# Hybrid encoder layer on eight cores: first tile read in float32, second tile's x projected inside the mixer, 21 weight pieces cast straight into slots

## The chip, the cores and the metric

The kernel runs on the 8 cores of one Trainium2 chip; each core takes one of 8 prompt streams and one of 8 running streams, and none talks to another. The metric is the device time in microseconds of the slowest core.

## The reference

One encoder layer, for a prompt of 4096 frames and a sample of 64 frames per core, with width 1024:

```python
proj = x @ w_in                                   # z | x,B,C | dt | q | k | v
xbc  = silu(causal_conv4(x_B_C, conv_hist))       # width-4 depthwise convolution
y    = ssd_scan(xs, softplus(dt), -exp(a_log), B, C, state) + d_skip * xs
y    = gated_rms_norm(y, z, ssm_norm_w)           # 8 heads x 64, state 128
o    = window_attention(q, k, v)                  # 8 heads, 2 KV heads, window 128, sinks, ALiBi
h    = LN1(alpha * x + [y ; o] @ w_out)
out  = LN2(alpha * h + (silu(h @ w_gate) * (h @ w_up)) @ w_down)   # d_ff 2816
```

The last convolution rows, the scan's state and the last window of k and v are returned too.

## The kernel before

The rows of x go in tiles: tile 0 is the sample (64 rows, one block), tiles 1 to 8 are 512 prompt rows each, in four blocks of 128. Each tile is projected (z, q, k, v, dt, x with B and C), convolved, mixed (scan and attention, block by block), multiplied by w_out, normalised, and then run through gate/up and down. Tiles are software-pipelined: the mixer of tile t runs on the engines between the down steps of tile t-1, and the convolutions of tile t between the gate/up steps of t-1. Tiles 0 and 1 run together, with no down steps to fill the mixer; there `warm` (L647) issues spare matmuls (5 ahead of `mt`, 3 of `ya`, 4 of `st`, 10 of `dtb`).

One list, `ORDER`, holds all stages as (stage, tile, index), and each of the five engine programs walks it, issuing its part: TensorE multiplies, ScalarE and VectorE share the copies out of the eight PSUM banks, GpSimd does small normalisation steps and the affine of LayerNorm. `dense` gives projections one of four banks in turn, `two` a pair of banks from three pairs.

The weights are 43 float32 pieces `wp[w]` of 128 x 2048 (z 0-1, q 2-3, k and v 4, x with B and C 5-8, gate and up in turn 9-30, down 31-42, three for each quarter of the output columns). They are needed in bf16 by every tile, through a ring of 6 slots (`slots`), piece after piece in the list `LOADS`: projections of tile 1, projections of tile 2, gate/up/down of tile 1, projections of tile 3, and so on. A cast during a transfer is issued from GpSimd's queue:

- The nine projection pieces of tile 1 are cast into the slots (L524), and SP's queue stores them to a bf16 scratch `wscr` (L468).
- The other 34 are converted from `wp` to `wscr` (L502): 22 during the first projections, 12 around gate/up of tile 1. SP (L464) loads them from there into slots; six pieces are loaded through GpSimd's queue (L532).
- w_out is cast into SBUF (L557).

x comes twice: cast to bf16 through GpSimd's queue into `xb` (L537), for TensorE's transposes (L666), and as float32 through SP's queue into `hb` (L475), for the residual. `hb` has two sets of four; tile 2 uses set 0. `decay`, `MT` and the projected x share `pre_ld`, and `PT`, `xdte` and `xsD` of the mixer share `xT`; so tile 2 can be transposed only after mixer 1, and its x projected only after that.

The first projections in `ORDER` run x piece by piece for tiles 0 and 1, each followed by its convolutions (VectorE, L1201; ScalarE taps L1000 and SiLU L1007), then k, v, dt, q, z. The second projections run z, q, k, v, dt, x, between the last steps of mixer 1 and the transposes of h (L858), which need ScalarE's normalised rows (L1084). Gate/up is L879 (L891 for the sample), down L911 (L913 for the sample).

Of the kernel before, what the change touches and what calls it, by code (L numbers as in the profile page):

```python
# [23 lines left out]
FIRST = (5, 6, 7, 8, 4, 2, 3, 0, 1)  # L24
# [14 lines left out]
def build(NP=32):  # L39
# [44 lines left out]
    with es:  # L84
# [35 lines left out]
        xb_s, UZ_s, kT_s = sample(1024), sample(512), sample(2, 256)  # L120
# [56 lines left out]

        def ix(t, b):

            return b if t else 4  # L180
# [20 lines left out]
        def decay_of(t):  # L201
            return decay if t else decay_s

        def MT_of(t, par):
            return MT[par] if t else MT_s
# [41 lines left out]
        d_conv = [sem(f"d_conv{i}") for i in range(15)]  # L247
        d_first = [sem(f"d_first{i}") for i in range(P_G)]
        d_store = [sem(f"d_store{i}") for i in range(P_G)]
        d_xbs, d_xs, d_ys, d_rows = sem("d_xbs"), sem("d_xs"), sem("d_ys"), sem("d_rows")  # L250
        d_slot = [sem(f"d_slot{i}") for i in range(RING)]
        d_xb = [sem(f"d_xb{i}") for i in range(4)]
# [30 lines left out]
        def projections(t):  # L283
            out = [("kvh", t, 0)]
            for st, n in (("z", 2), ("q", 2), ("k", 1), ("v", 1), ("dt", 1), ("kvo", 1), ("hal", 1), ("x", 4)):
                if st != "kvo" or t == LAST:
                    out += [(st, t, i) for i in range(n)]
            return out

        def first_projections():  # L290

            out = [("kvh", 1, 0), ("hal", 0, 0), ("hal", 1, 0)]
            before_ = []
            for i in range(4):
                out += [("x", 0, i), ("x", 1, i)]
                for u in (0, 1):
                    for c in (2 * i, 2 * i + 1):
                        out += [("cv", u, c)] + [("cs",) + p for p in before_]
                        before_ = [(u, c)]
            out += [("halo", 0, 0), ("halo", 1, 0)] + [("cs",) + p for p in before_]  # L300
            for st, n in (("k", 1), ("v", 1), ("dt", 1), ("kvo", 1), ("q", 2), ("z", 2)):
                for i in range(n):
                    out += [(st, u, i) for u in (0, 1) if (st, u) not in (("kvo", 1), ("dt", 0))]
                if st == "dt":
                    out.append(("ini", 0, 0))
            return out
# [4 lines left out]
        ORDER = [("xb", 0, 0), ("xb", 1, 0), ("xt", 0, 0)] + [("xt", 1, c) for c in range(4)]  # L311
        left = []
        for t in range(1, NT + 1):
# [15 lines left out]
            ORDER += interleave(proj[:-1], side, 1) + proj[-1:] if proj else side  # L329
# [11 lines left out]
            if t + 1 < NT:  # L341
# [4 lines left out]
            xts = [("xt", t + 1, c) for c in range(4)] if t + 1 < NT else []  # L346
            if t < NT:
# [7 lines left out]
                queue = list(dn)  # L355
                for item in main:
# [31 lines left out]
        LOADS, load_no, slot_sum = [], {}, []  # L388
        for it in range(1, NT + 1):
            for t, ws in ((it, range(P_G) if it > 1 else FIRST), (it - 1, range(P_G, NPC))):  # L390
                if 1 <= t < NT:
                    for w in ws:
                        n = load_no[(t, w)] = len(LOADS)
                        LOADS.append((t, w))
                        slot_sum.append((slot_sum[n - RING] if n >= RING else 0) + 16 * (n >= P_G + RING))

        def group(w):

            return ((w - P_G) // 2, 2) if w < P_D else (11 + (w - P_D) // 3, 3)
# [4 lines left out]
        def piece_here(e, t, w):  # L404
            n = load_no[(max(t, 1), w)]
            if n < P_G + RING:
                e.wait_ge(d_first[w], 16 if n < P_G else 32)
            else:
                e.wait_ge(d_slot[n % RING], slot_sum[n])

        def used(t, w):
# [9 lines left out]
            if w < P_G:  # L421
                return (pe_tail, 4 + w - P_X + 1) if t == LAST else (pe_x, 2 * no("x", t, w - P_X))
# [1099 lines left out]
```

## Time and profile before

| | |
|---|---|
| time, median of 3 runs | 1707.55 us (1706.39 to 1708.84) |
| span of the profiled execution (slowest core) | 1703.7 us; its own time is not recorded apart |
| spans of the 8 cores | 1697.9 to 1703.7 us |
| mean granted clock, median by die | 0.980 and 0.973 |
| busy: TensorE, VectorE, ScalarE, GpSimd | 92%, 57%, 35%, 29% |
| chain that ended last | TensorE 81%, VectorE 6%, DMA 5% |

The page is of the slowest core. Busy shares are means over the span; the first 412 us differ from the rest. The span runs from the first instruction to the last; the device time also holds what lies around it. "x8" is a count of instructions, "L879" a line of the kernel, and "A <- B" after an idle time means that A waited for B.

### The profile page before, as it was taken

To read this page: it belongs to the slowest core of one execution; us is meant where nothing else is said; L and a number is where in the kernel's file an instruction comes from. 1 tells how busy PE (TensorE), PEld (TensorE's weight loads), DVE (VectorE), ACT (ScalarE), POOL (GpSimd) and SP (SyncE) were. 2 spreads that over 40 slices of the span, in tenths; PEclk is the share of its full clock that TensorE was granted. 3 is DMA by queue.
4 is the path that set the end of the run, shared out by engine and by line. 5 is a ranking of instruction groups with operands and counts; after the bars stand their busy time and mean duration, and the time that the engine had idled before them with its cause. 6 is when DMAs were issued, how large, how long until landed. Compare 5 with 4: busy or idle time off the path is not lost.

```text
span 1703.7 us, 32205 instructions; the slowest of 8 cores (1697.9 to 1703.7 us)
## 1 busy us (share of the span) xinstructions
PE 1574.3 (92%) x11118; PEld 956.5 (56%) x11118; DVE 975.6 (57%) x1503; ACT 600.9 (35%) x974; POOL 491.8 (29%) x517
## 2 busy tenths in 40 slices
PE   3778779999999999999999999999999999997996
PEld 2444535577546764576546754576446764575455
DVE  2638237384575847485566747485656737486114
ACT  2455313342433342343433443343333443343210
POOL 1222023010740147001820146011810155012803
PEclk9889989999999999999999999999999999998998
DMA  9899979922546235623555255613553245512533
GB/s 185 188 157 179 123 173 198 208 69 100 181 157 180 72 137 186 203 83 115 183 169 144 72 172 175 192 69 125 186 195 106 80 163 177 169 69 81 198 118 118
DMA packets 68376, 249.43 MB, mean 146 GB/s; under 512 B 8310, under 2 KB 8566, under 8 KB 67484
## 3 DMA queue, kind: packets, MB, share of 16 engines
q1 hardware_dynamic: 54368, 193.71, 35.4%
q0 software_dynamic: 13552, 53.11, 17.2%
q8 instruction: 96, 1.57, 0.4%
q14 instruction: 60, 0.49, 0.1%
q10 hardware_dynamic: 300, 0.55, 0.1%
HBM read 257.49 MB, written 39.87 MB: 175 GB/s over the span
## 4 chain that ended last, share of the span: by engine, by line
PE 81%; DVE 6%; DMA 5%; issue 4%; ACT 2%; POOL 1%; DVEq 0%; ACTq 0%; SPq 0%; POOLq 0%
PE bank L879 35%; PE bank L911 16%; PE bank L700 8%; PE bank L849 6%; PE bank L687 3%; DMA sb_slot<-wscr 3%; PE bank L858 2%; DMA sb_hT<-x 1%; PE bank L773 1%; PE bank L758 1%; PE bank L762 1%; DVE sb_F L1201 1%; PE bank L793 1%; PE bank L719 1%; PE bank L666 1%
## 5 line engine op out<-in xcount | busy, mean ns | idle before, releaser
L879 PE MATMUL bank<-sb_hT,sb_slot 128*128 128x512 bf16 x2816 | 610.7, 379 | 3.0 <-DVE sb_hT L1346 1.4
L879 PEld LDWEIGHTS bank<-sb_hT,sb_slot 128*128 128x128 bf16 x2816 | 274.6, 98 | 333.1 <-issue 4.1
L911 PE MATMUL bank<-sb_slot,sb_act 128*128 128x256 bf16 x2816 | 332.6, 274 | 5.7 <-DVE sb_act L1366 3.2
L911 PEld LDWEIGHTS bank<-sb_slot,sb_act 128*128 128x128 bf16 x2816 | 273.2, 99 | 52.4 <-issue 13.0
L1366 DVE TENSOR_TENSOR sb_act<-sb_sgf,bank 128x512 bf16<-128x512 f32 x176 | 118.3, 684 | 260.7 <-PE bank L879 248.8
L1201 DVE SCALAR_TENSOR_TENSOR sb_F<-sb_pre,sb_cf,sb_F 128x512 f32<-128x512 bf16 x192 | 243.4, 1269 | 19.5 <-ACT sb_F L1000 6.1
L1101 ACT ACTIVATE sb_sgf<-bank 128x512 f32<-128x512 f32 x176 | 105.1, 597 | 405.7 <-PE bank L879 365.1
L700 PE MATMUL bank<-sb_xT,sb_slot 128*128 128x512 bf16 x768 | 178.5, 390 | 27.5 <-DMA sb_slot<-wscr 16.4
L514 POOL TENSOR_TENSOR sb_hb<-sb_hb,sb_cf 128x1024 f32<-128x1024 f32 x61 | 152.1, 2493 | 25.6 <-ACT sb_hb L1112 24.9
L516 POOL TENSOR_TENSOR sb_hb<-sb_hb,sb_cf 128x1024 f32<-128x1024 f32 x61 | 151.9, 2490 | 9.0 <-POOL sb_hb L514 0.4
L700 PEld LDWEIGHTS bank<-sb_xT,sb_slot 128*128 128x128 bf16 x768 | 76.2, 100 | 118.9 <-issue 38.0
L849 PE MATMUL bank<-sb_wout,sb_mix 128*128 128x512 bf16 x528 | 119.3, 379 | 0.7 <-DVE sb_sgf L1281 0.5
L584 POOL TENSOR_SCALAR sb_rms<-sb_rss 128x2 f32<-128x2 f32 x33 | 6.3, 191 | 386.0 <-ACT sb_gn L1073 386.0
L506 POOL TENSOR_SCALAR sb_l_ve<-sb_l_mv 128x1 f32<-128x1 f32 x66 | 15.9, 241 | 346.5 <-DVE sb_l_mv L1138 345.3
L1337 DVE SCALAR_TENSOR_TENSOR sb_hb<-sb_hb,bank 128x1024 f32<-128x1024 f32 x32 | 39.1, 1221 | 94.9 <-PE bank L849 94.9
L1381 DVE SCALAR_TENSOR_TENSOR sb_hb<-sb_hb,bank 128x256 f32<-128x256 f32 x128 | 52.8, 416 | 60.2 <-PE bank L911 59.6
L537 POOL DMA_DIRECT2D sb_hT<-x x32 | 17.4, 554 | 236.0 <-PE bank L879 236.0
L849 PEld LDWEIGHTS bank<-sb_wout,sb_mix 128*128 128x128 bf16 x528 | 51.5, 98 | 57.3 <-issue 2.1
L1136 DVE BATCH_NORM_STATS2 sb_l_st<-sb_hb 128x6 f32<-128x512 f32 x128 | 81.7, 680 | 1.5 <-issue 1.1
L1193 DVE CAST sb_pre<-bank 128x512 bf16<-128x512 f32 x32 | 22.1, 692 | 99.9 <-PE bank L700 99.9
L1031 ACT ACTIVATE sb_xT<-bank 128x1024 bf16<-128x1024 f32 x64 | 65.7, 1026 | 11.1 <-PE bank L762 11.0
L1079 ACT COPY sb_mix<-bank 128x1024 bf16<-128x1024 bf16 x33 | 33.3, 1010 | 101.9 <-PE bank L840 101.9
(215 smaller groups left out, 1828.9 us busy)
## 6 DMA issues: line engine op xcount, KB each, us to landing
sb_slot<-wscr SPq DMA_DIRECT2D x297, 512.0 KB, 4.2
sb_hb<-x SPq DMA_DIRECT2D x32, 512.0 KB, 9.7
y<-sb_hb POOLq DMA_DIRECT2D x32, 512.0 KB, 4.0
wscr<-wp POOLq DMA_DIRECT2D x30, 512.0 KB, 67.5
sb_slot<-wscr SPq DMA_DIRECT2D x32, 384.0 KB, 5.0
sb_hT<-x POOLq DMA_DIRECT2D x32, 256.0 KB, 8.5
sb_slot<-wp POOLq DMA_DIRECT2D x9, 512.0 KB, 23.0
wscr<-sb_slot SPq DMA_DIRECT2D x9, 512.0 KB, 9.9
```

Source lines behind the costliest of these rows:

```text
L514: e.tensor_tensor(out=dst[:], in0=dst[:], in1=cfc(gcol, 1024), op=ALU.mult).then_inc(mine, 1)
L516: e.tensor_tensor(out=dst[:], in0=dst[:], in1=cfc(bcol, 1024), op=ALU.add).then_inc(mine, 1)
L700: m = e.matmul(pt[:, 0:T], sl[:, kc, cols(cc)], xT[:, kc, :] if t else xT_s[:, kc, :], start=kc == 0, stop=kc == 7)
L849: m = e.matmul(bank(k + dh), mix[par][:, kc, :], wout[:, kc, dh * 512:(dh + 1) * 512], start=kc == 0, stop=kc == 7)
L879: m = e.matmul(pt, sl[:, kc, cols(jj)], hT[:, kc, :], start=kc == 0, stop=kc == 7)
L911: m = e.matmul(pt[:, 0:256], act_b[:, f, cols(b)], w_, start=f == 0, stop=f == 21)
L1031: e.activation(out=PT[g].rearrange("p a b -> p (a b)"), in_=pair(k), func=AF.Exp, scale=0.125).then_inc(EV[("sc", t, i)][0], 1)
L1101: e.activation(out=sg[jj], in_=bank(BK[("gu", t, j, 0)]), func=AF.Silu).then_inc(EV[("gu", t, j, 0)][0], 1)
L1136: e.bn_stats(out=s["st"][:, hh * 6:(hh + 1) * 6], in_=src[:, hh * 512:(hh + 1) * 512]).then_inc(mine, 1)
L1201: e.scalar_tensor_tensor(out=acc[a][:, 0:T], in0=pre_of(t)[:, i, k:k + T], scalar=cf[:, CW + i * 4 + k:CW + i * 4 + k + 1], in1=acc[a][:, ...
L1366: e.tensor_tensor(out=act_b[:, j, :], in0=sg[jj], in1=bank(BK[("gu", t, j, 1)]), op=ALU.mult).then_inc(EV[("gu", t, j, 1)][0], 1)
L1381: e.scalar_tensor_tensor(out=h, in0=h, scalar=ALPHA, in1=bank(BK[("dn", t, u)])[0:p1, 0:256], op0=ALU.mult, op1=ALU.add).then_inc(EV[("dn" ...
```

## The change

1. **Tile 1 and the sample are transposed in float32.** `xb_s` and the bf16 copy of tile 1 are gone; the transposes read `hbS` and `hb[1]`, which SP loads first, with the identity ahead and the rest of cf behind them. The results fill a pair of banks.
2. **Projections of tiles 0 and 1 rotate over eight banks** (tile 2's x in the mixer over two), and their order changes: x, k, v, dt, z, q, with the convolutions of one channel of both tiles at a time between them.
3. **Tile 2's x is projected inside mixer 1** (`xc`, a piece in two halves), after its transposes, which move in too. For this the mixer of tiles 0 and 1 keeps `PT`, `xdte`, `xsD`, `decay` and `MT` in `hb[0]`, whose float32 rows of tile 2 SP loads after that mixer. The spare matmuls stay.
4. **21 pieces are cast into slots.** Of the 34 pieces that were converted, 13 still are (`AHEAD`: all 11 gate pieces and up pieces 10 and 12; two issued ahead of the mixer, eleven between its steps). The other 9 up pieces and the 12 down pieces are cast into their slots (`ld`, placed after the last use of the slot's old piece), and SP stores each to the scratch (`keep`). A slot may be cast into or loaded when its old piece has been used and its store is done; neighbouring pieces share a semaphore (`KEEP_OF`, `all_kept`). Tile 2's projections come as k, v, dt, q, z.

The core of the diff (of `sp_program`, `pool_program`, the order and the semaphores):

```diff
+AHEAD = tuple(range(P_G, P_D, 2)) + (P_G + 1, P_G + 3)
...
+            KEEP_OF[w] = (w if w < P_G else 40 + (w - P_D) // 3 if w >= P_D else 10 + i // 2 if not up else
+                          20 if w in AHEAD else 30 + i // 2)
...
+            if t == 2:
+                return out + [("k", t, 0), ("v", t, 0), ("dt", t, 0), ("q", t, 0), ("q", t, 1), ("z", t, 0), ("z", t, 1)]
...
+            def conv_of(c):
+                return [("cv", 0, c)] + ([("cs", 1, c - 1)] if c else []) + [("cv", 1, c), ("cs", 0, c)]
+
+            out = [("kvh", 1, 0), ("hal", 0, 0), ("hal", 1, 0)] + both("x", 0)
+            out += both("x", 1) + conv_of(0) + both("x", 2) + conv_of(1) + both("x", 3) + conv_of(2)
+            out += both("k") + conv_of(3) + both("v") + [("dt", 1, 0), ("ini", 0, 0), ("kvo", 0, 0)] + conv_of(4)
+            out += both("z", 0) + conv_of(5) + both("z", 1) + conv_of(6) + both("q", 0) + conv_of(7)
+            out += [("halo", 0, 0), ("halo", 1, 0), ("cs", 1, 7)] + both("q", 1)
...
+                    between = [[("xt", 2, 0), ("xt", 2, 1)], [("xt", 2, 2), ("xt", 2, 3), ("hal", 2, 0)]]
+                    between += [[("xc", 2, c)] for c in range(8)]
+                    mixed = []
+                    for item in main:
+                        if item[0] in ("st", "ya", "mt") and between:
+                            mixed += between.pop(0)
+                        mixed.append(item)
+                        if item[0] in ("seg", "bb", "os") and ahead:
+                            mixed.append(ahead.pop(0))
...
+        for n in range(P_G, len(LOADS)):
+            if cast_here(n):
+                ORDER.insert(ORDER.index(last_use(*LOADS[n - RING])) + 1, ("ld", 1, n))
...
+            def keep(n):
+                t, w = LOADS[n]
+                nk = chunks(w)
+                piece_here(e, t, w)
+                e.dma_start(out=wscr_v[w][:, 0:nk, :], in_=slots[n % RING][:, 0:nk, :]).then_inc(kept(w), 16)
...
+            for n in range(P_G, len(LOADS)):
                 t, w = LOADS[n]
                 if w == P_D and t + 1 < NT:
                     load_x(t + 1)
+                if n == load_no[(2, SECOND[5])]:
+                    e.dma_start(out=cf[:, L1G:], in_=cf_d[:, L1G:]).then_inc(d_rows, 16)
+                if not cast_here(n):
+                    load(n)
+                if n - 2 >= P_G and cast_here(n - 2):
+                    keep(n - 2)
...
+                if n >= RING:
+                    e.wait_ge(*used(*LOADS[n - RING]))
+                    if cast_here(n - RING):
+                        e.wait_ge(*all_kept(LOADS[n - RING][1]))
...
+                return bank(claim([rot["dense"] % (8 if key[1] < 2 else of)], key, n))
...
+                    elif t == 1:
+                        for b in range(4):
+                            e.wait_ge(d_x[b], 16)
+                        for c in range(2):
+                            for b in range(4):
+                                m = e.transpose(pair(k)[:, cols(4 * c + b)], hb[1][b][:, cols(2 * i + c)], ident_f)
```

## Rows read from the trace of the kernel before

**Rows 1.** The page: busy tenths in 40 slices, TensorE and DMA engines.

```profile
PE   3778779999999999999999999999999999997996
...
DMA  9899979922546235623555255613553245512533
```

**Rows 2.** Stages of the start: length, busy us of each engine, granted clock, DMA share, GB/s.

```profile
27.92:96.15 68.23, 51.94 (x417) 34.25 (x415) 34.55 (x72) 29.91 (x61) 11.81 (x23) 0.87 0.94 191
96.15:128.87 32.72, 22.19 (x140) 11.01 (x138) 16.82 (x33) 18.46 (x44) 9.27 (x19) 0.79 0.99 145
128.87:141.29 12.42, 11.31 (x85) 5.66 (x83) 10.88 (x20) 7.98 (x18) 2.03 (x5) 1.00 1.04 166
...
176.47:238.89 62.42, 45.10 (x291) 25.81 (x289) 13.25 (x20) 14.74 (x20) 7.64 (x8) 0.85 0.96 140
238.89:326.36 87.47, 86.40 (x704) 44.76 (x705) 47.70 (x59) 25.93 (x49) 26.24 (x20) 1.00 0.85 199
326.36:411.58 85.22, 82.21 (x744) 63.10 (x744) 55.80 (x101) 29.62 (x48) 8.48 (x19) 0.98 0.31 88
```

**Rows 3.** Waits of TensorE, 0 to 340 us: total, times, longest.

```profile
PE bank L700 <- DMA sb_slot<-wscr: 16.4, 3, 8.0
...
PE bank L700 <- ACT sb_act L979: 11.1, 3, 4.7
```

**Rows 4.** TensorE in order of time: transposes of x, and of h (L858).

```profile
24.46 3.62 PE L666 MATMUL bank<-sb_cb,sb_hT 128*128 128x128 bf16 x32 [13.44 <-DMA sb_hT<-x]
...
168.93 0.61 PE L666 MATMUL bank<-sb_cb,sb_hT 128*128 128x128 bf16 x8
...
198.94 1.04 PE L858 MATMUL bank<-sb_cf,sb_hb 128*128 128x128 f32 x8
```

**Rows 5.** The chain in order of time, second projections.

```profile
184.35 3.45 PE bank L849 x16
...
195.20 1.25 ACT sb_hb L1084
...
199.23 39.42 DMA sb_slot<-wscr
```

**Rows 6.** DMA queues, 76 to 92 us: packets, MB, share of 16 engines.

```profile
q0 software_dynamic: 614, 1.65, 70.8%
q1 hardware_dynamic: 614, 2.20, 43.9%
```

**Rows 7.** DMA issues, 60 to 100 us: count, KB each, median us to landing.

```profile
sb_hb<-x SPq DMA_DIRECT2D x4, 512.0 KB, 24.2
```

**Rows 8.** VectorE in order of time: convolution steps, sample tile and tile 1.

```profile
34.02 2.42 DVE L1201 SCALAR_TENSOR_TENSOR sb_F<-sb_act,sb_cf,sb_F 128x128 f32<-128x128 bf16 x6
38.02 4.83 DVE L1201 SCALAR_TENSOR_TENSOR sb_F<-sb_pre,sb_cf,sb_F 128x512 f32<-128x512 bf16 x6 [1.57 <-ACT sb_F L1000]
```

**Rows 9.** DMA, 30 to 65 us: GpSimd's queue, casts, stores.

```profile
q0 software_dynamic: 915, 2.99, 58.7%
...
wscr<-sb_slot SPq DMA_DIRECT2D x7, 512.0 KB, 8.2
...
sb_slot<-wp POOLq DMA_DIRECT2D x3, 512.0 KB, 8.8
```

**Rows 10.** TensorE by line, 128.87 to 141.29 us: the spare matmuls.

```profile
L647 PE MATMUL bank<-sb_cb 128*128 128x512 bf16 x12 | 3.1, 380 | 0.0
```

**Rows 11.** DMA issues, 180 to 240 us: loads from the scratch.

```profile
sb_slot<-wscr SPq DMA_DIRECT2D x9, 512.0 KB, 34.6
```

**Rows 12.** DMA, 240 to 300 us: SP's queue, loads, conversions.

```profile
q1 hardware_dynamic: 2141, 7.82, 46.0%
...
sb_slot<-wscr SPq DMA_DIRECT2D x14, 512.0 KB, 8.6
wscr<-wp POOLq DMA_DIRECT2D x5, 512.0 KB, 8.9
```

**Rows 13.** TensorE in order of time: last step of the first down group.

```profile
349.46 1.39 PE L913 MATMUL bank<-sb_slot,sb_act_s 128*64 128x256 bf16 x11
```

More of the change, by code:

```diff
@@ L290, in first_projections, with both @@
         def first_projections():
[L292 to L305, printed above, removed]
+            def both(st, i=0):
+                return [(st, 0, i), (st, 1, i)]
+            def conv_of(c):
[5 more added lines that the diff above has]
+            out += [("halo", 0, 0), ("halo", 1, 0), ("cs", 1, 7)] + both("q", 1)
             return out
@@ L345, in build @@
             before_stage = {"dtb": 3, "ya": 1, "oa": 1, "pv": 1, "mt": 3}
-            xts = [("xt", t + 1, c) for c in range(4)] if t + 1 < NT else []
+            xts = [("xt", t + 1, c) for c in range(4)] if t > 1 and t + 1 < NT else []
             if t < NT:
@@ L355, in build @@
                 queue = list(dn)
+                if t == 1:
+                    ahead = [("cvt", 1, w) for w in AHEAD]
+                    ORDER += ahead[:2]
+                    ahead = ahead[2:]
+                    between = [[("xt", 2, 0), ("xt", 2, 1)], [("xt", 2, 2), ("xt", 2, 3), ("hal", 2, 0)]]
[7 more added lines that the diff above has]
+                            mixed.append(ahead.pop(0))
+                    main = mixed + sum(between, []) + ahead
                 for item in main:
@@ L707, in pe_program @@
                         m.then_inc(pe_tail, 1)
+                elif st == "xc":
+                    if i == 0:
+                        for c in range(4):
+                            e.wait_ge(*EV[("xt", t, c)])
+                    piece_here(e, t, P_X + i // 2)
+                    sl = slots[slot_of(t, P_X + i // 2)]
+                    pt = dense(("x", t, i), 1, 2)
+                    for kc in range(8):
+                        m = e.matmul(pt, sl[:, kc, cols(i % 2)], xT[:, kc, :], start=kc == 0, stop=kc == 7)
+                    m.then_inc(pe_x, 1)
                 elif st == "k":
@@ L928, in act_program @@
                     e.wait_ge(pe_xt, no("xt", t, i))
-                    pt = bank(BK[("xt", t, i)]).bitcast(BF16)
+                    pt = pair(BK[("xt", t, i)]) if t < 2 else bank(BK[("xt", t, i)]).bitcast(BF16)
                     if t == 0:
@@ L991, in act_program @@
                                         in_=tl[125:128, :] if t else tl[61:64, :]).then_inc(d_tail, 16)
+                elif st == "xc" and i % 2 == 0:
+                    if i == 0:
+                        e.wait_ge(dve_hal, t + 1)
+                    e.wait_ge(pe_x, XN[(t, i)])
+                    e.copy(out=Upre[:, i, 3:515], in_=bank(BK[("x", t, i)])).then_inc(EV[("x", t, i)][0], 1)
                 elif st == "cv":
```

229 lines of the change are left out of this document (126 added, 103 removed).

## The prediction, written before the changed kernel was run

> **What bounds the kernel now.** I first read the page's slices [rows 1]: TensorE is at 90% or more from about a sixth of the span on; only the first seven slices are ragged, and in those the 16 DMA engines are saturated. All the edits lie there (the first tile, and the pieces of tile 1). I then cut this stretch into stages [rows 2]: start-up (to 27.9 us), first projections (68.2 us), first mixer (80.3 us, to 176.5), second projections (62.4 us, to 238.9), gate/up of tile 1 (87.5 us), down of tile 1 inside mixer 2 (85.2 us). TensorE is busy for 51.9 of 68.2 and 45.1 of 62.4 us in the two projection stages, 11.3 of 12.4 in a mixer block and 86.4 of 87.5 in gate/up. The DMA share is 0.85 to 1.04 until 326 us and 0.31 afterwards. The waits [rows 3] say what is missing: weights from the scratch (16.4 us) and banks that ScalarE empties late because convolution stands before the copy (11.1). Ahead of these, TensorE waits 13.4 us for casted x [rows 4]. The chain [rows 5] goes through 39.4 us of one weight load just ahead of gate/up.
>
> So this stretch is bound by DMA and by the order of work, not by TensorE. After it the kernel repeats one pattern at TensorE's pace, and what is gained or lost before 412 us is carried to the end.
>
> **Start-up.** x (4 x 512 KB) and xs go uncast through SP's queue, while six casts go through GpSimd's. Where both queues had work, 76 to 92 us, each moved 614 packets, in 26 ns a pair [rows 6]. Ahead of the first transposes now stand the identity, xs and x, about 700 packets: 18.3 us, plus 3 us before the first moves: x lands at about 21.5, against 24.5. The same load, behind heavy scratch conversions, took 24.2 us to land [rows 7]; issued from 2 us that is 26, the other bound. The rest of cf follows x (128 packets, 3.5 us), and ScalarE and VectorE both start with a wait for it: 25 us, so the first copy out of a bank ends near 28. The 32 transposes took 3.45 us in bf16, 0.108 each; float32 ones in the second projections took 0.11 each, and the bf16 ones took half their first time later on (eight in 0.61 with the drain of the last) [rows 4], so I count 3.5 to 7 us. They queue behind copies with three bank pairs: the first x projection starts at about 30, against 27.9. Cost 2 us (-3 to +6).
>
> The Trainium skill (DMA: Bandwidth & Descriptors, Queues, rings and completion order) states that each DMA engine takes turns between its queues packet by packet. The equal counts agree with it. By that rule x gets half the turns, and lands at 21.5 beside casts of 4 KB; were the turns by bytes or in order of issue, it would stand behind the six casts (22 us of engine work) and land near 28.
>
> **First projections.** Work of TensorE here at its later pace (16 matmuls of 512 columns in 3.45 us [rows 5], so 0.216 each; narrower ones in proportion): x 20.8 us, k and v 4.4, q 8.6, z 8.7, the rest 2.9: 45.4. Before, convolutions blocked the copies of the next x, with four banks. Now eight banks rotate and the convolutions of a channel pair stand between all projections. VectorE then sets the end. Six narrow steps took 2.42 us and six wide ones 4.83 [rows 8]; for one channel of both streams that is 3.65, with ScalarE's hand-offs 4.05. It starts about 11 us after the first x, at 41; eight channels take 32.4, and copies of x, v, dt, ini and q stand between them, 8 us by an estimate of twelve copies at 0.3 to 0.7 and their waits: 81.5, with TensorE (75.4 at best) waiting for it a little. The mixer starts at 81.5, against 96.15: -14.6. Bounds: TensorE's work alone gives 77, twice the hand-offs 86. The three casts behind the first six have their slots free at about 33, 38 and 44 and took 8.8 us [rows 9]; they are needed after 60, so they are hidden.
>
> **First mixer.** It takes the eight xc groups (64 matmuls of 512 columns at 216 ns: 13.8 us) and tile 2's transposes (3.5 us before). The spare matmuls stay: 12 per block, 3.1 us busy [rows 10], so the new work does not take their place but comes on top. In a block TensorE is idle 1.1 of 12.4 us, VectorE is busy 10.9 and ScalarE 8.0 [rows 2]. Three xc groups add 5.2 us of TensorE and about 1 us of copies to each of the others, so these engines stay hidden (12 of 17 us), and a block becomes 16.9: +4.5 twice, +3 for the block with two groups. The transposes go into the second slot, where TensorE is idle for a third (22.2 of 32.7 us busy from 96 on): +2. At the end the 7.5 us of transposes and last mt (168.9 [rows 4] to 176.5) shrink by 3.5, to the wait for the last normalisation. Sum 80.3 + 4.5 + 4.5 + 3 + 2 - 3.5 = 90.8 us. End 172.3, against 176.5. Bounds: half of xc hidden gives 84; if every move between engines slips with them, 97.
>
> **Second projections.** The 62.4 us lose x: 13.8 us of work, 16.4 of waits for its pieces [rows 3], and what x lost at a slower clock (the granted clock is 0.85 in this stage). What is left: k, v, dt 4.3, oa 3.5, q 6.9, z 7.7, transposes of h 4.3: 26.7. A new wait appears: q and z now stand behind the transposes of h, which need the last LayerNorm. That chain runs from the end of oa at 187.8 to the end of ScalarE's hb at 196.45, 8.7 us [rows 5], part of which was behind q copies; I take 7.2, and only v and dt (2.6) lie beside it: 4.6 us idle, about 1 for the clock after it. Stage 32.3; gate/up starts at 204.6 against 238.9: -34.3. Bounds: no idle time 27; the whole chain, 38. The pieces are there: those of x use slots freed before 70 us, and SP's loads took 34.6 us when 12 conversions of 512 KB stood in GpSimd's queue at once [rows 11], but 8.6 us when conversions came one by one [rows 12], as the 13 that remain now do.
>
> **Gate/up with casts into slots.** Work per pair of pieces: before, two loads and one conversion; now one load, one cast, one store. A cast costs the engines what a conversion did (58.7% of 35 us for 2.99 MB is 3.6 us a piece [rows 9]), a load or store about 1.8 (46% of 60 us for 7.82 MB [rows 12]): 7.2 us in a step of 7.84, as before (7.3). The volume is no new bound; the order is. A slot is free for a cast only when its old piece is stored, and two neighbouring up pieces share one semaphore, so every other cast waits for the store of the piece after its own. That loop is cast plus store once in two steps, 15.7 us. Conversions took 8.9 and casts 8.8 us, stores 8.2: 17.1, 1.4 more than it may. It slips over four rounds by 5 us, against a reserve of 6 to 7 (a cast is issued two steps ahead of use: 15.7 - 8.9). So almost no stall in gate/up; at the start of down the third down piece, issued behind the blocked one and beside 2 MB of x, is late by 3 us. Bounds: casts at 7 and stores at 6, nothing; casts at 10 and stores at 8 make the ninth pair 2 us late and the first down pieces 8, with x about 12 in all.
>
> **Down.** All 12 pieces are now cast and stored: 12 x 5.4 = 65 us of DMA work in 85 us that had a share of 0.31 with loads alone. The first group's last step stands at 349.5 to 350.9 us [rows 13], 24 us after down began; a group is three casts (11 us), issued when the group two before it is used up. I take it as hidden; 5 us if the three come one behind the other with their stores (16 us) and x. GpSimd waits in its own order for these slots; behind it stand small normalisation steps of later blocks, which have that much time.
>
> **Sum.** Mixer start -14.6 (the 2 us of the start-up are in it), mixer +10.5 (90.8 for 80.3), second projections -30.1 (32.3 for 62.4), gate/up 0, down +3: -31.2. The profiled execution spans 1703.7 us; no time of its own is recorded, so I put the 3.85 us up to the median of 1707.55 around it. 1672.5 + 3.85 = **1676.4 us**.
>
> **Rivals.**
> (a) The first projections gain, but the mixer gives back more: xc lies on a chain that passes through all engines, in banks 0 and 1 only, and the LayerNorm wait is whole. For it: 11.3 of 12.4 us are busy, no room. Against it: VectorE and ScalarE have room. Mixer 97 instead of 91, 4 more us at h, 4 at down: 1690.
> (b) Slots, on the other side of no change: a round of cast and store is far above 15.7 us. At x us a round, five rounds lose 5(x - 15.7) less the reserve of 6.5. It decides against the change from x = 23.2 on (37.5 - 6.5 = 31); at 27, 50 us are lost: 1726. For it: loads near 35 us in a backlog [rows 11]; against it: 8.2 to 8.9 when paced [rows 9, 12].
> (c) DMA was the only bound: the mixer runs as now, with xc in its gaps (10.6 less), and down waits for nothing (3 less): 1663. For it: VectorE idles 1.5 and ScalarE 4.4 us of a block; against it: TensorE's own 1.1.
> (d) The slots' gain is eaten exactly: the wait for pieces moves from the second projections to down (31 us): 1707, no change.
>
> **How the numbers follow.** Forecast (1668 to 1684) 0.50; (a) 0.24; (c) 0.13; (b) 0.09; (d) 0.04. The range 1659 to 1697 holds the forecast and most of (a) and (c). About 0.2% (3.4 us) is what a measurement of this kernel can tell from no change. Faster 0.87, same 0.04, slower 0.09.
>
> **What the changed profile would show.** x transposes near 22 to 26 us; first scores near 81; mixer blocks of 17 us with xc in the middle ones; TensorE waiting 4 to 5 us for ScalarE's hb; no wait over 2 us for a scratch load ahead of gate/up, which starts near 205; eleven steps of 7.84 us; 3 us of waiting for a cast at the first down group; the end of down 31 us earlier and the rest shifted alone. Wrong would be the forecast if gate/up steps are longer than 8 us, or the mixer block exceeds 18.

## The result and the profile after

The changed kernel takes **1696.67 us** (median of four; three lie at 1694.41 to 1697.06, one at 1962.36) against 1707.09 (1706.39 to 1708.84), 10.4 us less. The ratio without the one at 1962.36 is 0.9927, 95% interval 0.9907 to 0.9947, which is 9 to 16 us. The forecast was 31 us. The profiled execution took 1697.06 us for a span of 1695.6, so 1.5 us lie around the span, not the 3.85 that I had put there. In some executions (that of 1962.36 us, and most in the sets of e9 to e17 below, the kernel before's too) cores run for 100 us or more at a granted clock of about 0.81, so for those sets I compare the spans of cores whose mean clock is 0.981 or more (the undisturbed ones).

The page answers [rows 1]: from the third slice to the seventh the DMA engines are at five to eight tenths, where four of these five stood at nine before.

```profile
PE   2769799799999999999999999999999999997996
...
DMA  9886568954554255723563245723563344512633
```

The stages, in the columns of [rows 2]: first projections from the first wide one on, first mixer to its first steady block, one steady block, second projections, gate/up, down of tile 1 (the last two between the same events as before).

```profile
41.43:99.44 58.01, 46.73 (x391) 31.38 (x389) 33.60 (x69) 28.86 (x61) 7.82 (x15) 0.88 0.93 173
99.44:139.09 39.65, 28.41 (x186) 14.66 (x187) 18.90 (x37) 20.25 (x46) 1.96 (x4) 0.83 0.59 146
139.09:155.48 16.39, 15.86 (x107) 8.20 (x108) 11.59 (x21) 10.20 (x21) 3.62 (x8) 1.00 0.53 66
190.40:223.26 32.86, 28.21 (x227) 19.62 (x225) 10.49 (x19) 11.79 (x15) 2.13 (x6) 0.90 0.21 65
223.26:310.74 87.48, 86.41 (x707) 44.73 (x705) 47.49 (x58) 26.52 (x50) 31.59 (x23) 1.00 0.82 194
310.74:401.98 91.24, 82.79 (x744) 63.25 (x744) 55.80 (x101) 29.62 (x48) 14.32 (x29) 0.96 0.63 145
```

On this core the stages' lengths are near the forecast from the mixer to gate/up: the mixer runs from 99.44 to 190.40, 91.0 us (forecast 90.8), second projections take 32.9 (32.3), gate/up 87.5 as before. These boundaries come 18 to 19 us later than forecast, since the mixer starts at 99.4 and not at 81.5. Down takes 91.2 us where it took 85.2 (forecast 3 us more, measured 6.0). On the seven other cores the mixer is 87.8 to 88.5 us long, at a granted clock of 0.94 to 0.96 against 0.92 on this one. So the agreement to 0.2 us is in part luck. The waits of TensorE, 0 to 340 us (total, times, longest), answer [rows 3]:

```profile
PE bank L726 <- DMA sb_hb<-x: 19.6, 1, 19.6
PE bank L990 <- DMA sb_slot<-wp: 6.5, 2, 5.9
...
PE bank L742 <- DVE sb_act L1254: 5.8, 1, 5.8
PE bank L937 <- ACT sb_hb L1168: 4.7, 1, 4.7
PE bank L726 <- ACT sb_act L1010: 4.2, 1, 4.2
PE bank L739 <- ACT sb_act L1043: 3.2, 1, 3.2
```

The 16.4 us for scratch loads are gone, and the 4.7 for LayerNorm (L937) were forecast as 4.6. The other lines are the wait for float32 x, one for the copies behind it (L726, 4.2), one for cast pieces at down (L990), and two for VectorE and ScalarE (L742, L739) in the middle of the projections. TensorE in order of time, against [rows 4]:

```profile
28.01 3.65 PE L726 MATMUL bank<-sb_cf,sb_hb 128*128 128x128 f32 x16 [19.64 <-DMA sb_hb<-x]
35.81 3.65 PE L726 MATMUL bank<-sb_cf,sb_hb 128*128 128x128 f32 x16 [4.16 <-ACT sb_act L1010]
39.26 1.47 PE L767 MATMUL bank<-sb_act,sb_slot 128*128 128x128 bf16 x16
40.56 1.04 PE L773 MATMUL bank<-sb_slot,sb_act 128*128 128x256 bf16 x8
41.43 3.62 PE L767 MATMUL bank<-sb_xT,sb_slot 128*128 128x512 bf16 x16
```

And ScalarE in order of time, around 60 us:

```profile
58.05 0.36 ACT L1065 COPY sb_act<-bank 32x256 f32<-32x256 f32 x1
58.79 7.04 ACTq L1069 DMA_DIRECT2D conv_s<-sb_act  x1
65.93 0.59 ACT L1058 CAST sb_pre<-bank 128x512 bf16<-128x512 f32 x1 [7.52 <-issue]
```

ScalarE stands for 7.04 us at one issue, that of a 12 KB store of the sample's convolution rows. On the eight cores it is 7.0 to 9.1 us. Before the change the same issue took 0.50 us, at 63.5 us.

SP stood as long at an issue of its own in this trace, that of cb at 15.39 us, so such a hold is not ScalarE's alone:

```profile
15.39 7.97 SPq L557 DMA_DIRECT2D sb_cb<-cb  x1
```

At the start of down TensorE waits 0.54 and 5.94 us for cast pieces, and the granted clock falls. TensorE in order of time, and three windows (columns of [rows 2]):

```profile
312.30 1.36 PE L990 MATMUL bank<-sb_slot,sb_act 128*128 128x256 bf16 x11 [0.54 <-DMA sb_slot<-wp]
319.61 4.41 PE L990 MATMUL bank<-sb_slot,sb_act 128*128 128x256 bf16 x22 [5.94 <-DMA sb_slot<-wp]
```

```profile
311.00:319.00 8.00, 2.12 (x15) 1.15 (x13) 0.39 (x2) 2.75 (x4) 3.17 (x6) 0.85 0.99 152
319.00:327.00 8.00, 7.39 (x55) 5.95 (x56) 2.08 (x5) 0.28 (x1) 0.00 (x0) 0.72 1.06 240
327.00:335.00 8.00, 6.97 (x74) 4.83 (x71) 6.88 (x12) 3.24 (x4) 0.00 (x0) 1.00 1.02 246
```

### The profile page after: what moved, and what is told of

Read it like the earlier page. It is cut to its first block, busy times and chain, and to the rows that moved or that the text cites. A ratio compares the mean times of both kernels' runs of the same rounds, so it can differ in the third digit from the quotient of the medians.

```text
span 1695.6 us, 32201 instructions; the slowest of 8 cores (1688.1 to 1695.6 us)
## 1 busy us (share of the span) xinstructions
PE 1572.4 (93%) x11118; PEld 960.8 (57%) x11118; DVE 974.8 (57%) x1502; ACT 599.2 (35%) x974; POOL 485.7 (29%) x506
## 4 chain that ended last, share of the span: by engine, by line
PE 83%; DVE 6%; issue 4%; DMA 3%; ACT 2%; POOL 1%; ACTq 0%; DVEq 0%; SPq 0%; POOLq 0%
PE bank L958 35%; PE bank L990 16%; PE bank L767 8%; PE bank L928 6%; PE bank L754 4%; PE bank L937 2%; DMA sb_cf<-cf 2%; DMA sb_slot<-wp 1%; PE bank L852 1%; PE bank L783 1%; PE bank L841 1%; PE bank L837 1%; PE bank L872 1%; PE bank L796 1%; DVE sb_l_st L1219 1%
## 5 line engine op out<-in xcount | busy, mean ns | idle before, releaser
L990 PE MATMUL bank<-sb_slot,sb_act 128*128 128x256 bf16 x2816 | 333.6, 274 | 11.8 <-DMA sb_slot<-wp 6.5
L990 PEld LDWEIGHTS bank<-sb_slot,sb_act 128*128 128x128 bf16 x2816 | 273.4, 99 | 59.1 <-issue 19.3
L767 PE MATMUL bank<-sb_xT,sb_slot 128*128 128x512 bf16 x704 | 157.8, 381 | 0.0
L767 PEld LDWEIGHTS bank<-sb_xT,sb_slot 128*128 128x128 bf16 x704 | 69.3, 98 | 79.2 <-issue 1.6
L1115 ACT ACTIVATE sb_xT<-bank 128x1024 bf16<-128x1024 f32 x56 | 57.6, 1028 | 11.2 <-PE bank L841 11.1
## 6 DMA issues: line engine op xcount, KB each, us to landing
wscr<-wp POOLq DMA_DIRECT2D x13, 512.0 KB, 12.1
```

Of the source, the lines that this page charges most:

```text
L767: m = e.matmul(pt[:, 0:T], sl[:, kc, cols(cc)], xT[:, kc, :] if t else xT_s[:, kc, :], start=kc == 0, stop=kc == 7)
L990: m = e.matmul(pt[:, 0:256], act_b[:, f, cols(b)], w_, start=f == 0, stop=f == 21)
L1115: e.activation(out=PT_of(t, g).rearrange("p a b -> p (a b)"), in_=pair(k), func=AF.Exp, scale=0.125).then_inc(EV[("sc", t, i)][0], 1)
```

## The experiments

Each is the changed kernel with one edit unless said otherwise. "First scores" is the start of the first mixer (changed kernel: 99.4 to 103.3 us on the eight cores, forecast 81.5). "Mixer and second projections" is from there to gate/up (120.0 to 120.8 us on seven cores, 123.8 on core 7).

**e1: the store by SP**, behind its first nine stores of pieces, and no longer by ScalarE

```diff
             for n in range(2, P_G):
                 keep(n)
+            e.wait_ge(*EV[("tail", 0, 3)])
+            e.dma_start(out=convs_d[:, :], in_=tail_s[61:64, :]).then_inc(d_tail, 16)
```

> The changed kernel, with the sample's last convolution rows stored from SP's queue (after its nine stores of pieces) and no longer from ScalarE's. Theory A: in the changed kernel this issue holds ScalarE for 7.04 us (58.79 to 65.83), VectorE then idles 5.5 us and TensorE waits 9.0 us in all behind them; without it first scores come 6 to 9 us before 99.4, and the time is 1688 to 1691. Theory B (rival): the chain of convolutions on VectorE sets the end of the projections anyway, and the store's hold lies beside it; first scores within 2 us of 99.4, time 1695 to 1697.

1689.6 and 1690.9 us, ratio 0.990 (0.9875 to 0.9925); first scores 92.6 to 95.4, the first wide x projection unchanged (41.5 to 43.3; 41.4 to 44.0 in the changed kernel). ScalarE goes through this stretch without a stop. So its hold was on the path, and worth 6 to 7 us.

**e2: cf waited for later** (ScalarE's and VectorE's first wait for cf, with what they compute from it first, moved to the first convolution, behind the copies of transposes; ScalarE's side is shown)

```diff
-            e.wait_ge(d_cf, 16)
...
             for st, t, i in ORDER:
+                if st == "cv" and prelude[0]:
+                    e.wait_ge(d_cf, 16)
...
+                    prelude[0] = False
```

> The changed kernel, with the wait for the rest of cf, and what ScalarE and VectorE compute from it first, moved from the head of both programs to the first convolution. Theory A: the 4.2 us that TensorE waits between the two halves of tile 1's transposes come from this wait and the table load behind it, so the first x projection starts at 35 to 37 instead of 39.3 and first scores 3 to 5 us earlier: 1692 to 1694. Theory B (rival): cf is needed for the first convolution anyway and VectorE's chain has no reserve, so the wait moves there: time within 1 us of the changed kernel's.

1691.1 us (1689.3 to 1694.4), ratio 0.9908 (0.9882 to 0.9933). The first wide x projection starts at 35.3 to 37.4 instead of 41.4 to 44.0, first scores at 92.1 to 97.2; the hold of ScalarE is still there (6.4 to 9.3). The wait of 4.2 us between the two halves of the transposes was that for cf, with what stands behind it; its removal gave somewhat more than Theory A had.

**e7: three casts held back until x has landed**

```diff
                     for n in range(RING):
+                        if n == 3:
+                            for b in range(4):
+                                e.wait_ge(d_x[b], 16)
                         load_cast(n)
```

> The changed kernel; GpSimd issues three casts, waits until tile 1's x has landed, then the other three. Theory A: x lands at 28 us because each of its packets takes turns with a cast packet (755 packets in 12 us, 32 ns a pair) until all is through; with three casts (384 packets) ahead x lands at 20 to 22 us and cf 2 us later, the first x projection starts at 32 to 34 instead of 41.4, and the time falls by 5 to 8 us to 1689 to 1692. Theory B (rival): the later casts come too late for x, z and q projections, or VectorE's chain takes the gain: first scores within 2 us of 99.4 to 102, time 1695 to 1698.

1684.5 us (1683.5 to 1686.2), ratio 0.9874 (0.9855 to 0.9894), more than either theory gave. Transposes start at 22.4 to 23.9 (28.0 to 29.5 before this edit), the first wide x projection at 31.0 to 34.0, first scores at 87.2 to 91.3. DMA of the changed kernel, 16 to 28 us, in the columns of [rows 6]:

```profile
q0 software_dynamic: 376, 1.37, 66.5%
q1 hardware_dynamic: 379, 1.35, 38.1%
```

Both queues move as many packets, as in [rows 6], but a pair takes 12 us / 376 = 32 ns, where I had counted 26. The cast packets wrote 3.6 KB each here (1.37 MB / 376) and 2.7 KB in [rows 6]. The Trainium skill ("DMA: Bandwidth & Descriptors", Queues, rings and completion order) has each engine take turns between queues packet by packet. The equal counts agree: in [rows 6] they are equal though one queue's packets are 2.7 KB and the other's 3.6 KB, so the turns there do not go by bytes.

x landed at 28.0 us, which is also the figure that the prediction gave for turns by bytes or in order of issue. The equal counts speak against both, so that is a coincidence. This edit also shortened ScalarE's hold, to 6.1 to 6.8 us (7.0 to 9.1), which is some 2 of its 12 us.

**e8: e1, e2 and e7 together**

> The changed kernel with three edits together: the store of the sample's last convolution rows from SP's queue, the wait for cf moved to the first convolution, three casts ahead of x. Theory A: these are what the start-up and the first projections lost against the forecast, and they add up: first scores at 82 to 87 us, time 1679 to 1684. Theory B (rival): VectorE's chain of convolutions and copies (44 us for eight channels and what stands between) is the bound of the stage once two of them are in, and the sum is cut short: first scores at 88 to 92, time 1685 to 1689.

1679.3 us (1678.6 to 1679.5), ratio 0.9841 (0.9824 to 0.9859). TensorE in order of time on the slowest core:

```profile
23.60 5.18 PE L731 MATMUL bank<-sb_cf,sb_hb 128*128 128x128 f32 x32 [14.40 <-DMA sb_hb<-x]
28.62 1.06 PE L772 MATMUL bank<-sb_act,sb_slot 128*128 128x128 bf16 x16
...
82.68 0.38 PE L844 MATMUL bank<-sb_act 128*128 128x512 bf16 x1 [2.37 <-ACT sb_uq L1043]
```

The first wide x projection starts at 29.9 to 32.4, first scores stand at 81.3 to 83.5 and gate/up at 202.5 to 206.8: the forecast's places, 30, 81.5 and 204.6. So with the start-up and the hold taken out, nothing of size is missing ahead of gate/up. The places are reached by other means than forecast, though: the sum had six casts beside x, this kernel has three.

**e5: w_out and the rows of tile 2 issued only when the store has landed**

```diff
+                    e.wait_ge(d_tail, 16)
                     e.dma_start(out=wout[:].rearrange("p k c -> p (k c)"), in_=w_out_d[:, :]).then_inc(d_wout, 16)
```

> The changed kernel; GpSimd issues w_out and tile 2's rows only when ScalarE's store of the sample's last convolution rows has landed. Theory A: ScalarE's hold of 7.04 us at that store is a fetch of instructions (two packets of the instruction queue, which moved at 62 to 64 us) behind w_out's heavy packets, issued 2 us before; without them in the queue the issue takes under 1.5 us and the time falls as with the store moved to SP's queue, to about 1690. Theory B (rival): the hold belongs to the first store issued from ScalarE as such, or to something else on SP's queue; it stays at 7 to 9 us and so does the time, 1695 to 1698.

1694.4 us, ratio 0.9932 (0.9913 to 0.9952). ScalarE still stands 5.0 to 7.2 us at the issue, 6.0 in the mean of the eight cores, against 7.0 to 9.1, mean 8.4: w_out and the rows of tile 2, held back together, are some 2.4 us of it. My theory A fell.

**e9: the same store, from ScalarE, 33 us later**

```diff
+                if (st, t, i) == ("q", 1, 1):
+                    e.wait_ge(*EV[("tail", 0, 3)])
+                    e.dma_start(out=convs_d[:, :], in_=tail_s[61:64, :]).then_inc(d_tail, 16)
```

> As the changed kernel, but ScalarE issues the store of the sample's convolution rows at its last step of the first projections (q of tile 1, second half, near 95 us) instead of at 59 us, from the same queue and with the same bytes. Theory A: the 7 to 9 us for which ScalarE stood at this issue belong to the moment (the first projections with w_out, stores and the engines' own instruction packets all in the DMA engines); near 95 us the same issue takes under 3 us, and the first scores stand at 93 to 97 us (changed kernel 99.4 to 103.3); time near 1691. Theory B: any issue from ScalarE costs some 7 us as long as the DMA engines are saturated (their share is about 0.99 there too); the hold is found again at 95 us, the first scores stand at 98 to 103 us and the time stays at 1695 to 1698, unless banks wait for nothing else there.

ScalarE in order of time:

```profile
92.88 0.50 ACTq L1008 DMA_DIRECT2D conv_s<-sb_act  x1
```

0.5 us at an issue with the DMA engines still saturated; first scores 92.2 to 95.1, as when SP issues it. The time was 1705 us and the ratio 1.001 (0.9969 to 1.0051), of disturbed cores; the spans of the others are 1679.5 to 1687.2 (22 cores, median 1683), the changed kernel's 1688.1 to 1695.6 (8 cores, median 1692).

**e12: four stores of 256 columns, one behind each piece of x**

```diff
-                        if i == 3:
+                        if t == 0:
+                            q = slice(i * 256, (i + 1) * 256)
...
+                            e.dma_start(out=convs_d[:, q], in_=tl[61:64, q]).then_inc(d_tail, 16)
```

> As the changed kernel, but ScalarE stores the sample's convolution rows in four parts of 256 columns, one behind each piece of x, instead of all of them behind the last piece. In the runs so far two packets of an instruction queue moved 3 to 6 us into each hold and the hold ended some 2 us later; with the issue at 92 us it took 0.5 us. Theory A: an issue stands still only while such a refill of instructions is outstanding; of the four issues (near 44, 49, 54 and 59 us) those ahead of the refill take 0.5 us and one or two take several. Theory B: every issue of ScalarE in this crowded stretch is slow, each of the four takes 5 us or more, and the first scores stand 10 us or more later than 99 to 103 us.

ScalarE in order of time:

```profile
41.86 0.54 ACTq L1070 DMA_DIRECT2D conv_s<-sb_act  x1
...
46.86 0.26 ACTq L1070 DMA_DIRECT2D conv_s<-sb_act  x1
...
54.05 0.25 ACTq L1070 DMA_DIRECT2D conv_s<-sb_act  x1
...
58.30 0.25 ACTq L1070 DMA_DIRECT2D conv_s<-sb_act  x1
```

None of the four is held, not even the one at 58.3 us, the place of the 7 us. First scores 91.5 to 95.1; the times, with disturbed cores, have a ratio of 0.9955 (0.9878 to 1.0032), the spans of the others are 1678.3 to 1687.9 (24 cores, median 1684). Theory B fell outright. Theory A is not borne out either: the fourth issue took 0.25 us while the packets of the queues that the profile calls instruction moved only at 60 to 62 us. What all runs have in common is this: where ScalarE's first DMA issue of the program fell at 48 to 61 us, some us ahead of those packets, it was held 5.0 to 9.4 us. A first issue at 41 to 44 us, or at 91 to 94, took 0.5, and so did the kernel before's at 61 to 63, where those packets had moved by 54. Why is open.

**e10 and e15: x of tile 2 loaded behind the second quarter of the down pieces**

```diff
-                if w == P_D and t + 1 < NT:
+                if w == P_D + (6 if t == 1 else 0) and t + 1 < NT:
```

> As the changed kernel, but SP's queue issues the 2 MB of float32 x of tile 2 after the second quarter of the down pieces of tile 1 (12 us or more later) instead of ahead of the first. Theory A: the down wait of 5.3 to 6.6 us for cast pieces is one of volume, x beside the casts of the first two groups; without x it falls to 0 to 3 us, the time is 3 to 6 us lower, 1691 to 1694. Theory B: the wait comes from the casts' own order (a slot is free for a cast only when its old piece is used and stored), so x has no part in it: the wait stays at 5 to 7 us and the time at 1695 to 1698.

> The kernel with x of tile 2 loaded behind the second quarter of the down pieces again. Its down wait has been seen to fall from about 6 to 0 to 2.3 us, but pairs of cores ran a hundred microseconds at a granted clock of 0.81 in most runs of that set, this kernel's and the others', so its time is not known. Theory A: the wait's 4 to 6 us reach the end: 1688 to 1692. Theory B: the 2 MB moved into the mixer of tile 2 cost there what they gave: 1694 to 1698.

TensorE's wait for cast down pieces is 0 to 2.3 us (3.9 to 6.6 before this edit on the eight cores). The three executions with all cores undisturbed took 1688.0, 1688.6 and 1688.7 us, against 1696.7: 8 us for a wait of 6, more than e10's Theory A had (ratios over each set: 0.9982, 0.9934 to 1.003, for e10 and 0.9876, 0.9769 to 0.9982, for e15). Spans 1678.5 to 1688.3 (74 cores, median 1683; changed kernel 1692). On core 7, the slowest in both the changed kernel and e15, the wait is 5.5 us shorter (6.5 to 1.0), down 7.6 (91.24 to 83.59), the span 9.0. So about 2 us more are saved inside down, where the granted clock is higher, and 2 behind it, which stay unexplained. Two windows over the start of down in e15, against those of the changed kernel above:

```profile
311.00:319.00 8.00, 6.67 (x57) 5.47 (x58) 1.49 (x8) 3.20 (x6) 3.03 (x6) 1.00 1.02 194
319.00:327.00 8.00, 6.97 (x72) 4.95 (x70) 6.89 (x12) 3.27 (x5) 0.00 (x0) 1.00 1.01 217
```

Over the 16 us the changed kernel was granted 0.85 and 0.72, this one 1.00. What the 2 MB did is seen in DMA issues, 285 to 320 us, core 7, changed kernel and then e10:

```profile
sb_slot<-wp POOLq DMA_DIRECT2D x5, 512.0 KB, 13.2
wscr<-sb_slot SPq DMA_DIRECT2D x5, 512.0 KB, 13.5
...
sb_slot<-wp POOLq DMA_DIRECT2D x5, 512.0 KB, 8.8
wscr<-sb_slot SPq DMA_DIRECT2D x5, 512.0 KB, 7.6
```

Beside x, casts and stores take 5 us longer to land. The kernel before had a dip of the clock at the start of down as well:

```profile
326.00:334.00 8.00, 6.47 (x42) 4.67 (x43) 1.00 (x5) 2.98 (x5) 1.08 (x3) 0.79 1.04 260
```

**e6: a semaphore of its own for each cast piece**

```diff
-            KEEP_OF[w] = (w if w < P_G else 40 + (w - P_D) // 3 if w >= P_D else 10 + i // 2 if not up else
-                          20 if w in AHEAD else 30 + i // 2)
+            KEEP_OF[w] = (w if w < P_G else 100 + w if w >= P_D else 10 + i // 2 if not up else
+                          20 if w in AHEAD else 60 + i)
```

> The changed kernel with a semaphore of its own for every up and down piece that is cast, so a cast waits for the store of its own slot's old piece alone. Theory A: the 32.4 us that GpSimd waits for stores during gate/up, and the 5.9 us that TensorE waits at the first down group, come from the shared semaphores; GpSimd's waits fall under 8 us, TensorE's under 1.5, time 1691 to 1693. Theory B (rival): the first down pieces are late because of the volume (six casts, their stores and 2 MB of x at once); the wait stays at 4 us or more and the time within 2 us.

1697.2 us, ratio 0.9949 (0.9932 to 0.9967); down waits 5.3 to 8.2. The loop of cast and store of which the forecast spoke is there: in the changed kernel GpSimd's queue waits for stores, 220 to 330 us,

```profile
POOL sb_slot L605 <- DMA wscr<-sb_slot: 32.4, 5, 9.5
```

and in e6 one wait of it is left (core 5), longer than any of the five:

```profile
POOL sb_slot L605 <- DMA wscr<-sb_slot: 16.6, 1, 16.6
```

It is 12.8 to 17.4 us on the eight cores and ends at 313 to 320 us, when down has begun. So the shared semaphores do not set the wait at down, but e6 does not clear the stores of it. Two cores of the changed kernel do. On cores 5 and 6 the casts at 308 us waited for TensorE and not for a store, as on every core of e10 and e15, and yet TensorE waits 4.5 and 6.0 us at down. What is left there is that casts land late beside x's 2 MB (12.1 and 12.3 us, against 7.4 to 9.8 in e10 and e15).

**e11: four banks for the first projections, as before the change**

```diff
-                return bank(claim([rot["dense"] % (8 if key[1] < 2 else of)], key, n))
+                return bank(claim([rot["dense"] % of], key, n))
```

> As the changed kernel, but the projections of tiles 0 and 1 rotate over four banks again instead of eight; this undoes one part of the change alone. Theory A: the eight banks matter, since convolutions stand between the projections and TensorE would otherwise wait for a copy queued behind one: from the first x projection to the first scores 2 to 8 us longer than the 58 of the changed kernel, time 1699 to 1705. Theory B: VectorE's convolutions and ScalarE's hold set this stage whatever the banks are: within 1.5 us of the changed kernel, 1695 to 1698.

1695.1 us, ratio 0.9938 (0.9891 to 0.9984); first scores 97.5 to 101.1, no later than with eight banks. The eight banks give nothing in this order of work, with ScalarE's hold in it; Theory B held. Whether they matter once the hold is gone was not run.

**e3: no spare matmuls in the first mixer** (`warm` issues none)

> The changed kernel without the spare matmuls of the first mixer (70 of them are left out; nothing reads their results). Theory A (as predicted): TensorE is serially full in the mixer, xc comes on top of them, and 12 spare ones at 0.216 us are 2.6 us of each block: blocks of 16.4 become about 14, the mixer 8 to 12 us shorter, time 1685 to 1689. Theory B (rival): the moves between engines set a block, as before at 12.4 us, and the xc groups fill what the spare ones filled: 1 to 3 us in all, 1694 to 1696. Theory C: TensorE idles enough for its clock to fall to 1.2 GHz in the mixer, and nothing is gained or up to 5 us are lost.

1692.3 us (1691.0 to 1693.3), ratio 0.9911 (0.9892 to 0.9931); mixer and second projections 116.0 to 118.7. Windows of a steady block and of the stretch ahead of it (columns of [rows 2]):

```profile
120.00:141.00 21.00, 15.44 (x95) 8.85 (x98) 14.03 (x27) 10.14 (x22) 1.96 (x4) 0.76 0.49 90
141.97:156.01 14.04, 13.32 (x94) 6.96 (x95) 11.59 (x21) 10.00 (x22) 3.62 (x8) 1.00 0.71 88
```

A steady block falls from 16.4 to 14.0, by the spare matmuls' 2.4, as A said, but the clock is lower without them. In the first 40 us of the mixer it is 0.70 to 0.79 on the eight cores, against 0.83 to 0.91 with them; core 0, changed kernel and then e3:

```profile
100.05:140.05 40.00, 30.66 (x198) 16.43 (x203) 22.09 (x42) 21.49 (x49) 1.96 (x4) 0.87 0.59 146
100.52:140.52 40.00, 27.46 (x172) 15.43 (x177) 21.96 (x42) 21.43 (x48) 1.95 (x4) 0.70 0.66 151
```

The result lies between the theories: 4 us of the 8 to 12.

**e4: all of tile 2's x projected after the first mixer**

```diff
-                    between += [[("xc", 2, c)] for c in range(8)]
...
                 ORDER += last
+                if t == 1:
+                    ORDER += [("xc", 2, c) for c in range(8)]
```

> The changed kernel, with all eight xc groups behind the mixer's last step instead of between its steps (transposes of tile 2 still inside). Theory A (as predicted): the 13.8 us of xc in the mixer cost about 12, so moving them costs 2 us or little more, plus 1 to 3 us for q and z pieces, whose slots now come free only then: 1697 to 1702. Theory B (rival): the mixer hid them; 10 us more: 1706 or more.

1702.2 us (1700.2 to 1702.3), at the edge of Theory A's range, ratio 0.9967 (0.9954 to 0.9981); mixer and second projections 125.6 to 127.7, 6 us more. The projections after the mixer take 15.66 us at a granted clock of 0.89:

```profile
179.59:195.25 15.66, 15.66 (x65) 6.80 (x66) 2.57 (x5) 3.36 (x5) 1.07 (x3) 0.89 0.32 102
```

So the mixer hid about 6 of 15.7 us, and put the rest, about 10, on the path.

**e13 and e16: e8 and the late x. e14 and e17: the same without spare matmuls**

> The kernel with three casts held back until x has landed, cf waited for at the first convolution and the sample's rows stored by SP (1679.3 us), and with the x of tile 2 loaded behind the second quarter of the down pieces. Theory A: the down wait was x's volume: it falls from 3.5 to 6.4 us to 0 to 2 on every core, and the time is 3 to 5 us lower, 1674 to 1677. Theory B: gate/up now starts 18 us earlier than in the changed kernel while the casts keep their own pace, so a wait of 3 us or more stays: 1677 to 1680.

> Three casts held back until x has landed, cf waited for at the first convolution, the sample's rows stored by SP, x of tile 2 loaded late; again, since pairs of cores had a granted clock of 0.81 for a hundred microseconds in every run so far. Theory A: all missed terms are found, the time is the 1679.3 us without the late x less 4 to 6: 1673 to 1676, the forecast of 1676.4. Theory B: 1677 to 1681.

> As the run before, and without the spare matmuls of the first mixer. Theory A: the 3.5 to 5 us found for them in the changed kernel add up with the rest: 3 to 5 us below the run before, 1670 to 1673. Theory B: with the mixer 18 us earlier, tile 2's transposes and x meet w_out and the rows of tile 2 while these are still on their way, and TensorE's clock in the mixer falls further without spare work: within 2 us of the run before.

> The same without the spare matmuls of the first mixer, again for the same reason. Theory A: 3 to 5 us below the run before, 1668 to 1673. Theory B: TensorE's clock in the mixer falls far enough to take the gain away: within 2 us of it.

Every execution had disturbed cores, so the times are upper bounds: at best 1686.0 (e13), 1685.3 (e16, ratio 0.9891, 0.9796 to 0.9986), 1684.4 (e14) and 1680.1 (e17, ratio 0.990, 0.983 to 0.9971). Spans of undisturbed cores: e8 1669.5 to 1678.4 (32 cores, median 1674); e13 and e16 1662.2 to 1671.2 (28 cores, median 1666); e14 and e17 1659.6 to 1665.7 (30 cores, median 1663). On such a core of e16, TensorE's waits from 280 us on begin with these, and no wait for a cast piece is among them:

```profile
PE bank L842 <- DVE sb_act_s L1467: 1.1, 1, 1.1
PE bank L759 <- DVE sb_hbS L1478: 0.7, 1, 0.7
```

So the late x gives 8 us again, with gate/up 18 us earlier. Theory A of e13 held for the wait (0 to 2.2 us on the cores of e13 and e16); the gain is above the 3 to 5 us that it gave. The 3 us that leaving out the spare matmuls gives are small against the spread of these spans. Of the times from undisturbed executions, e8's 1679.3 is the lowest.

## Why the prediction was wrong

The direction held (faster, 0.87); the size did not: 31 us forecast, 10 measured. That the time lies just inside the stated range (1659 to 1697) says little, since the range was that of the rivals too. By spans, forecast 1672.5 and measured 1695.6, 23.1 us of difference. Step by step:

- **Start-up, cost 2 us: this term failed.** x landed at 28.0, not 21.5. The pair of packets took 32 ns instead of 26: 700 pairs make 22.4 us, with the 3 us ahead 25.4; the last 2.6 are not explained (by 28.0 us SP's queue had moved 842 packets, not 700, some of them of what stands behind x). The price of 26 ns came from [rows 6], a stretch with other packets. cf then came at 32.6, not 25: I saw the wait for it, but set it against copies at 28, and not against transposes that stand still behind it. The first wide x projection started at 41.4 instead of 30. That is 11 us; e2 and e7 took both parts away.
- **First projections, 51.5 us from the first x to the mixer: this term failed too.** It took 58.0. The chain of VectorE and its hand-offs was sized well: with ScalarE's store elsewhere the stage takes 51 to 53 us (e1, e9, e12). What I lacked is the 7 us hold of ScalarE at an issue, which the row of before gave as 0.5 us; a cost that no row of before showed, and that moves with where an issue falls. The eight banks, which I took as a condition of this step, are none (e11).
- **First mixer 90.8: 91.0. Blocks 16.9: 16.4.** The mechanism held, the closeness is in part luck: seven cores took 87.8 to 88.5. e4 shows the same from the other side: about 10 of 15.7 us of the new work are on the path.
- **Second projections 32.3: 32.9, the wait for LayerNorm 4.6: 4.7.**
- **Gate/up: eleven steps of 7.84, as forecast**; GpSimd's waits show the loop of cast and store, and its reserve held.
- **Down +3 us: mis-sized.** It was +6.0: the wait was 6.5, with a granted clock down to 0.72 about it, and e10 and e15 give 8 to 9 us back. I named two causes, a cast behind a blocked slot and 2 MB of x beside it, and priced the casts as if x were not there. Casts priced at 8.9 us and stores at 8.2 took 13.2 and 13.5 beside x. e10 and e15 show that x makes the difference; cores 5 and 6 have the wait with no slot blocked.

18.7 us (gate/up's start, 223.3 against 204.6), 3.0 (down, +6.0 against +3) and 1.5 behind down, unexplained, are the 23.1 but for rounding. Rival (a) had 1690 and a mixer that gives back more: wrong in mechanism, since the mixer gave back what was forecast or less. Rivals (b), (c) and (d) did not come: the wait that moved to down is 6.5 us, not 31. With the two missed terms taken out, the kernel comes near the forecast (e8, 1679.3 for 1676.4). By spans, which leave out the 3.85 us that were too many, its slowest core is 5.0 above (1677.5 against 1672.5), with gate/up's start 2.2 late and a down wait of 3.5 to 6.4 us on its cores still there.

## What to carry to other kernels

When a transfer is put ahead of casts, price it by the slowest pair of packets seen, and ask which engine's first instruction waits for what is queued behind it: holding back three casts and one wait for constants gave 12 and 6 us. Count a stall of TensorE with the clock that goes with it (5.5 us less waiting made down 7.6 us shorter). A bulk load beside a chain of casts and stores slows every link of it, so move it behind them. And an instruction that issues a small store sits in its engine's order like any other; put it on an engine that has nothing behind it.

## What the runs showed of the hardware

- An issue of a 12 KB store held ScalarE for 5.0 to 9.4 us on every core of the changed kernels where it was its first one and fell at 48 to 61 us, and 0.5 us at 91 to 94; a first issue of a quarter of it at 41 to 44 us took 0.5, as did the kernel before's at 61 to 63. Its cause is open. SP stood 8.0 us at an issue at 15.4 us.
- Cast packets (3.6 KB each) and plain ones in turn took 32 ns a pair at 16 to 28 us (e7's lines); with cast packets of 2.7 KB it was 26 ns [rows 6].
- Beside 2 MB of plain loads, casts and stores of 512 KB took 13.2 and 13.5 us to land, without them 8.8 and 7.6 (e10).
- Behind one wait of 5.9 us in an otherwise dense stretch the granted clock was 0.72 for 8 us; the same stretch without the wait had 1.00 (e15).
